# A second pair of score banks while an FFN's norm is made, and the norm's transposes in the bank of the turned outputs

### Which function is being tuned?

```python
n = rms_norm(h, attn_norm_g[l])
proj = jnp.einsum('bsd,de->bse', n, w_in[l])
q, k, v, xr, gr = jnp.split(proj, [...], axis=-1)
...
# per block of queries, for each of 4 heads
s1 = jnp.einsum('bhqd,bhkd->bhqk', q1_blk, k1) * scale + bias
s2 = jnp.einsum('bhqd,bhkd->bhqk', q2_blk, k2) * scale + bias
attn = jax.nn.softmax(s1, axis=-1) - lam * jax.nn.softmax(s2, axis=-1)
o = jnp.einsum('bhqk,bhkd->bhqd', attn, v)
...
o = rms_norm(o, subln_g) * (1.0 - lambda_init)
y_lru = bidirectional_rglru_group(xr, gr, ...)
mixed = jnp.concatenate([y_attn, y_lru], axis=-1)
h = h + jnp.einsum('bse,ed->bsd', mixed, w_out[l])
n2 = rms_norm(h, ffn_norm_g[l])
g = jnp.einsum('bsd,df->bsf', n2, w_gate[l])
up = jnp.einsum('bsd,df->bsf', n2, w_up[l])
h = h + jnp.einsum('bsf,fd->bsd', jax.nn.silu(g) * up, w_down[l])
return rms_norm(h, final_norm_g)
```

### What does the change do?

Between the last output projection of an FFN and its gate matmuls, scores may go to `ps_f` as well (`spare_from` to `spare_to`), every second step, with waits for what used those banks last. The norm's transposes no longer open one of the FFN's banks but go to `ps_t`, which grows from half a bank to a whole one. The last transposes come 7 steps after the last output projection instead of 4, a unit's turn one step later (which also puts off the start of an FFN), and the finish of a block's last tile moves into the next FFN's program on VectorE.

```diff
 def turn_step(u):
-    return close_step(u) + (10 if u < NH else 5)
+    return close_step(u) + (10 if u < NH else 6)
 
 
 def turned_step(u):
 
 
 def slot(k, g):
-    return k.ps_f if g < FFN_FROM and g % 2 else k.ps_s
+    return k.ps_f if k.in_f[g] else k.ps_s
 
 
 def block(i):
     def scores(g):
         u, kt = divmod(g, NT)
         h, _ = UNITS[u]
-        if g > FFN_FROM:
-            pe.wait_ge(k.s_p, g)
-        elif g >= 2:
-            pe.wait_ge(k.s_p, g - 1)
+        spare = g < FFN_FROM or k.spare_from <= g < k.spare_to
+        k.in_f[g] = spare and g > 0 and not k.in_f[g - 1]
+        if k.in_f[g] and newest[0] is not None:
+            pe.wait_ge(k.s_free, max(newest[0], newest[1]) + 1)
+        before = last_scores[k.in_f[g]]
+        if before is not None:
+            pe.wait_ge(k.s_p, before + 1)
+        last_scores[k.in_f[g]] = g
         if kt == 0:
             pe.wait_ge(k.d_q[u % 2], 16 * (u // 2 + 1))
         for w in range(2):
         pe.wait_ge(k.s_on, u + 1)
         if u:
             pe.wait_ge(k.s_mixa, u)
+        if k.turned_norm is not None:
+            pe.wait_ge(k.s_free, k.turned_norm + 1)
+        k.turns = u + 1
         for s in range(4):
             t = pe.transpose(out=k.ps_t[:, s, :], in_=k.on[:, s, :], identity=k.ident[:])
         t.then_inc(k.s_tro, 1)
 
-    k.at, k.bank, k.last = {}, {}, {}
+    k.at, k.bank, k.last, k.in_f = {}, {}, {}, {}
+    k.spare_from, k.spare_to = 0, 0
+    k.turned_norm, k.turns = None, 0
+    last_scores = {False: None, True: None}
     newest = [None] * 4
 
     def open_bank(r):
         b = min(free, key=lambda n: -1 if newest[n] is None else newest[n])
         if newest[b] is not None:
             pe.wait_ge(k.s_free, newest[b] + 1)
-        elif b < 2:
-            pe.wait_ge(k.s_p, FFN_FROM)
-        else:
+        if b < 2 and last_scores[True] is not None:
+            pe.wait_ge(k.s_p, last_scores[True] + 1)
+        elif b >= 2:
             pe.wait_ge(k.s_p, NSTEP)
         newest[b] = r
         k.bank[r] = (k.ps_f if b < 2 else k.ps_s)[:, b % 2, :]
                 k.last[load(i, "out", eh, n2)] = r
 
         def turn_norm(s):
-            while k.step < k.at[use(i, "O", s, 1)] + (4 if s == 3 else 5):
+            while k.step < k.at[use(i, "O", s, 1)] + (7 if s == 3 else 5):
                 yield None
             r = use(i, "T", s)
-            bank = open_bank(r).bitcast(BF16).rearrange("p (j q) -> p j q", j=DC)
+            bank = k.bank[r] = k.ps_t
+            pe.wait_ge(k.s_mixa, k.turns)
+            if k.turned_norm is not None:
+                pe.wait_ge(k.s_free, k.turned_norm + 1)
+            k.turned_norm = r
             pe.wait_ge(k.s_nb2, 4 * i + s + 1)
             for j in range(DC):
                 m = pe.transpose(out=bank[:, j, :], in_=k.nb2[s % 2][:, j * P:(j + 1) * P], identity=k.ident[:])
         yield from turn_norm(0)
         yield from out_projection(3, 0)
         yield from out_projection(3, 1)
+        k.spare_from, k.spare_to = k.step + 1, NSTEP
         for s in range(1, 4):
             yield from turn_norm(s)
-        while k.step < k.at[use(i, "T", 3)] + 2:
+        k.spare_to = k.at[use(i, "T", 3)] + 2
+        while k.step < k.spare_to:
             yield None
         pe.wait_ge(k.s_free, use(i, "T", 3) + 1)
         for h in range(2):
         i, h = divmod(u, NH)
         mix_free(u)
         dve.wait_ge(k.s_tro, u + 1)
-        dve.tensor_scalar(out=k.mix[i % 2][:, h, :], in0=k.ps_t[:].rearrange("p s q -> p (s q)"),
+        dve.tensor_scalar(out=k.mix[i % 2][:, h, :], in0=k.ps_t[:, 0:4, :].rearrange("p s q -> p (s q)"),
                           scalar1=k.cst[:, CC_SG:CC_SG + 1], scalar2=None, op0=ALU.mult).then_inc(k.s_mixa, 1)
 
     def far_bias(h):
         r = use(i, "T", s)
         dve.wait_ge(k.s_ffn, r + 1)
         dve.tensor_tensor(out=k.mix[i % 2][:, :, s * P:(s + 1) * P],
-                          in0=k.bank[r].bitcast(BF16).rearrange("p (j q) -> p j q", j=DC),
+                          in0=k.bank[r][:],
                           in1=k.prm[:, PC_G2:PC_G2 + DC].unsqueeze(2).to_broadcast([P, DC, P]), op=ALU.mult).then_inc(k.s_free, 1)
 
     def finish(i, s):
                 for n2 in range(2):
                     yield k.at[use(i, "O", s, n2)]
                     out_tile(i, s, n2)
+                if i and s == 0:
+                    yield k.at[use(i - 1, "D", 1, 1, 3)] + 4
+                    finish(i - 1, 3)
                 if s:
                     yield k.at[use(i, "O", s - 1, 1)] + 4
                     scale(i, s - 1)
             for s in (1, 2):
                 yield k.at[use(i, "T", s)]
                 keep_norm(i, s)
-            yield k.at[use(i, "O", 3, 1)] + 3
+            yield k.at[use(i, "O", 3, 1)] + 5
             scale(i, 3)
             yield k.at[use(i, "T", 3)]
             keep_norm(i, 3)
                         if h == 1 and n2 == 1 and s:
                             yield k.at[use(i, "D", 1, 1, s - 1)] + 4
                             finish(i, s - 1)
-            yield k.at[use(i, "D", 1, 1, 3)] + 4
-            finish(i, 3)
+        yield k.at[use(NB - 1, "D", 1, 1, 3)] + 4
+        finish(NB - 1, 3)
 
     far_bias(0)
     d = ffns()
             k.ps_s = psum(st, "s", [P, 2, TB])
             k.ps_f = psum(st, "f", [P, 2, TB])
             k.ps_o = psum(st, "o", [P, 3, TB])
-            k.ps_t = psum(st, "t", [P, 4, P], BF16)
+            k.ps_t = psum(st, "t", [P, DC, P], BF16)
             pe_weave(k, pe)
             sp_weave(k, sp)
             pool_weave(k, pool)
```

### What did one profiled run look like?

One profiled execution on the slowest core, in us unless ns is written; L12 is line 12 of the kernel. 1 busy time (PEld: TensorE's weight loads), 2 busy tenths in 40 slices (PEclk: granted clock), 3 DMA queues, 4 the chain that ended last, 5 costly groups with the idle time before them and its releaser, 6 DMA issues.

```text
span 2565.4 us, 49871 instructions; the slowest of 8 cores (2544.3 to 2565.4 us)
## 1 busy us (share of the span) xinstructions
PE 2362.7 (92%) x17046; PEld 1223.9 (48%) x17046; DVE 1267.2 (49%) x1804; ACT 1624.7 (63%) x1959; POOL 236.9 (9%) x381
## 2 busy tenths in 40 slices
PE   6998994898999899989998999899999999999798
PEld 2443441554555455545554555455545554555343
DVE  4788784335444544454445444544445444444533
ACT  3888887997656665666567656655566666656311
POOL 0311311001000100010002000200010001000100
PEclk9999997999999999999999999999989999999899
DMA  9444654584552533252325232523343334323544
GB/s 171 138 135 141 155 138 161 96 168 106 121 125 82 163 99 100 75 165 86 103 85 163 83 106 86 151 83 93 97 132 97 94 103 136 108 91 102 148 124 135
DMA packets 315001, 304.30 MB, mean 119 GB/s; under 512 B 12804, under 2 KB 277636, under 8 KB 313768
## 3 DMA queue, kind: packets, MB, share of 16 engines
q1 hardware_dynamic: 307592, 275.78, 36.4%
q0 software_dynamic: 7072, 25.17, 6.6%
q10 hardware_dynamic: 96, 0.16, 0.0%
HBM read 275.88 MB, written 69.75 MB: 135 GB/s over the span
## 4 chain that ended last, share of the span: by engine, by line
PE 65%; ACT 6%; issue 5%; DVE 5%; DMA 1%; POOL 1%; DVEq 0%; ACTq 0%; SPq 0%; POOLq 0%
PE ps_f L976 22%; PE ps_o L900 14%; PE ps_f L989 11%; PE ps_s L885 10%; ACT sb_PT L1073 4%; PE ps_f L952 4%; PE ps_s L976 2%; ACT sb_P L1068 1%; DVE sb_oo L1148 1%; PE ps_s L989 1%; DVE sb_PT L1137 1%; DVE sb_hblk L1220 1%; PE ps_f L966 0%; DMA out<-sb_hblk 0%; PE ps_t L909 0%
## 5 line engine op out<-in xcount | busy, mean ns | idle before, releaser
L1073 ACT ACTIVATE sb_PT<-ps_s,sb_farb 128x1024 bf16<-128x1024 f32 x781 | 874.2, 1119 | 530.4 <-PE ps_s L885 527.0
L976 PE MATMUL ps_f<-sb_mix,sb_wr 128*128 128x512 bf16 x2640 | 663.7, 381 | 14.4 <-DVE sb_actT L1285 11.3
L900 PEld LDWEIGHTS ps_o<-sb_Vt,sb_PT 128*128 128x128 bf16 x8192 | 542.9, 99 | 244.5 <-issue 59.3
L900 PE MATMUL ps_o<-sb_Vt,sb_PT 128*128 128x129 bf16 x8192 | 649.9, 223 | 8.5 <-DVE sb_oo L1148 5.1
L885 PE MATMUL ps_s<-sb_q,sb_kT 64*128 64x512 bf16 x1906 | 377.4, 391 | 65.6 <-DMA sb_q<-q_s 29.2
L976 PEld LDWEIGHTS ps_f<-sb_mix,sb_wr 128*128 128x128 bf16 x2640 | 218.6, 97 | 330.7 <-issue 141.0
L989 PE MATMUL ps_f<-sb_wr,sb_actT 128*128 128x512 bf16 x1300 | 326.0, 382 | 0.0
L1137 DVE TENSOR_TENSOR sb_PT<-sb_P,sb_strip 128x1024 bf16<-128x1024 f32 x184 | 224.5, 1225 | 183.8 <-ACT sb_P L1068 174.7
L1279 DVE SCALAR_TENSOR_TENSOR sb_tg<-sb_tg,ps_f 128x512 f32<-128x512 f32 x165 | 113.2, 686 | 388.2 <-ACT sb_tg L1091 388.2
L315 PE MATMUL ps_pj<-sb_nT,sb_w_in 128*128 128x512 bf16 x1024 | 261.7, 397 | 19.2 <-ACT sb_Vt L387 11.2
L1220 DVE TENSOR_TENSOR sb_hblk<-sb_hblk,ps_f 128x512 f32<-128x512 f32 x177 | 121.1, 685 | 310.3 <-PE ps_f L989 222.9
(11 more groups left out here) (118 smaller groups left out, 1807.1 us busy)
## 6 DMA issues: line engine op xcount, KB each, us to landing
sb_wr<-w_gate_b SPq DMA_DIRECT2D x88, 512.0 KB, 4.4
sb_wr<-w_up_b SPq DMA_DIRECT2D x88, 512.0 KB, 5.4
sb_wr<-w_down_b SPq DMA_DIRECT2D x80, 512.0 KB, 3.7
sb_xt<-x SPq DMA_DIRECT2D x32, 512.0 KB, 6.2
sb_wr<-w_out_b SPq DMA_DIRECT2D x32, 512.0 KB, 5.5
sb_hblk<-x SPq DMA_DIRECT2D x32, 512.0 KB, 4.5
out<-sb_hblk SPq DMA_DIRECT2D x32, 512.0 KB, 5.0
sb_A<-a_s SPq DMA_DIRECT2D x32, 256.0 KB, 3.9
```

Source lines behind the costliest of these rows:

```text
L900: m = pe.matmul(out_region(k, r), lhsT=k.PT[g % NPT][:, w, s * P:(s + 1) * P], rhs=k.Vt[:, kt, h, 0:129], start=(kt == 0 and r % 3 == 0), ...
L976: m = pe.matmul(bank, lhsT=w[:, j, f % 2 * P:(f % 2 + 1) * P], rhs=mix[:, j, :], start=(j == 0), stop=(j == DC - 1))
L1073: act.activation(out=k.PT[g % NPT][:], in_=slot(k, g)[:], func=AF.Exp, bias=k.farb[:, h, side:side + 1]).then_inc(k.s_p, 1)
```

### What were the times without the change?

| | before |
|---|---|
| median of 3 runs | 2558.7 us |
| profiled execution | 2566.7 us (span of its slowest core 2565.4 us) |
| TensorE busy | 2362.7 us, 92% |
| ScalarE busy | 1624.7 us, 63% |
| VectorE busy | 1267.2 us, 49% |
| granted TensorE clock, cores | 0.966 to 0.977 |

### What did the forecast say?

TensorE was taken to bound the kernel wherever it has both scores and FFN work. From 2559 us, 32 us for shorter steps and 5 us for turn and clock came off, giving 2522 us, 2503 to 2546 in 8 of 10 cases.

### What happened to the run time?

Change in run time: -1.3%.

| | before | after |
|---|---|---|
| lowest run | 2558.1 us | 2522.3 us |
| ratio, 95% interval | | 0.9868 (0.9826 to 0.9911) |
| slowest core's span in the profile | 2565.4 us | 2520.9 us |
| TensorE busy | 2362.7 us (92%) | 2333.2 us (93%) |
| granted TensorE clock, cores | 0.966 to 0.977 | 0.978 to 0.981 |

The kernel became 1.3% faster, some 34 us.

The account below looks back on a forecast made before the run.

Parts of the forecast that it names:

- Ten steps without FFN work shrink from 17.4 to 12.8 us, 32 us over seven FFNs: At the seam and around the norm, a second bank pair leaves steps exponential-bound at 1.12 us: 4.6 us saved per FFN.
- the 1.6 us put in for squares: Estimated ScalarE time for squares, included in the 12.8 us forecast for the ten steps without FFN work.
- 5 us for the hidden turn and a better clock: Turned outputs' 12.4 us wait for VectorE mostly hides behind FFN work reaching over the seam; fuller TensorE keeps its clock better.
- About nine steps in the norm and one at the seam; no FFN work added: Step count after the change: the norm grows three steps longer at the seam's expense, from six and four in the fourth FFN.
- The shared bank makes TensorE wait for VectorE in program order: Norm transposes share a bank with turned outputs, delaying scores; net 3 us per FFN gives about 2583 us; over 2% slower: 0.03.

### Why was the prediction right in its number and wrong in its reasons?

**The number.** The forecast was 2522 us, 37 us less; the kernel took 2522.3 us in its best run, and the ratio of 0.9868 gives 34 us less. Two errors of opposite sign made it so; the agreement is luck.

**The main cause.** Most of the gain is TensorE no longer waiting for VectorE at the ends of units (a unit is one head of one block of queries). With the turn of a unit's outputs one step later alone, and the FFN starts two steps later that follow from it, but no second pair of score banks, the kernel became 28 us faster (0.9889, against 0.9868 for the whole change). Three waits account for 23.7 us of that: the turn's for the normalised outputs (12.4 to 2.6 us), the gate and up matmuls' for the product of gate and up (11.2 to 1.9 us), the output projection's for the residual (12.8 to 8.2 us). Starting the FFNs two steps later with the turn left alone gave 17 us, so more than half of it is only where an FFN's tiles fall against VectorE's work on a closed unit. In the whole change the same three waits fell from 36.4 to 6.3 us on core 0. The scores' waits for the exponential fell from 31.3 to 17.3 us there, but waits for the shared bank, for an FFN bank that a residual still reads and for the normed tile rose from 11.1 to 29.2 us and took that back and more. Without the later turn the rest of the change still gave 25 us (0.9903): the product's wait fell to 1.0 us and the residual's to 5.7 us there too. The moved finish alone gives 8 us; the rest comes probably from the longer norm, which displaces the FFN as a later start does, but no run has it alone. The parts overlap, and their single gains must not be added.

**"Ten steps without FFN work shrink from 17.4 to 12.8 us, 32 us over seven FFNs."** This is the step that failed: steps with a second pair of banks, in the norm and at the seam (the steps in which the next FFN may not start yet), were to be bounded by the exponential alone. Norms and seams went from 128.3 us for 66 steps to 125.2 us for 74 on one core, 3 us instead of 32. If the eight extra steps are valued at the 0.87 us that a step's scores and values take in the timeline (0.32 + 0.55 us from start to start), that adds 7 us, 10 us in all. A step was priced at 1.28 us, exponential and squares included (the 1.6 us put in for squares, for which no row was given, measured 0.7 to 1.4 us in a norm). In the norms where only far tiles fall, those without a bias multiply on VectorE, it took 1.40 us, with waits for the shared bank among the steps and a ninth step on one pair; in the three norms beside near tiles it took 2.06 us. The forecast took the fourth FFN for all seven, and the long seam of twelve steps, which still has nine and only one pair, was not seen. Its own rows already spoke against that sum: all waits for the exponential were 27.2 us, less than the 32 us taken off, and they fell to 17.6 us.

**The pair itself works.** With the pair taken out and all else left, the kernel lost 31 us, 30 of them inside the norms (136.0 for 105.9 us on core 0). But the same change had made the norm longer and put its transposes into one bank, and those two cost about 26 us: the moved finish and the later turn together took 32 us off the kernel before, and with the long norm and the shared bank added, but no pair, only 6 us were left. The pair mostly pays for its own conditions. What all three add on top of the later turn is about 5 us by the ratios (0.9889 to 0.9868, with overlapping intervals) and 7 us by mean core spans. Whether a pair with the short norm would gain more was not tried.

**"5 us for the hidden turn and a better clock."** The right direction, much too small. The turn's wait did nearly vanish (12.4 to 2.8 us), and the granted clock rose a little (0.966 to 0.977 over the cores before, 0.978 to 0.981 after), but the later turn gave 28 us when measured alone. The 11.2 us of product waits and the 12.8 us of residual waits did not enter the sum, though both come from VectorE's program order and move with the FFN's start.

**"About nine steps in the norm and one at the seam; no FFN work added."** Nine in every norm, as counted. The seams became 0, 1 and 1 where they had 4, and 9 where they had 12.

**"The shared bank makes TensorE wait for VectorE in program order."** This way to a slower kernel was real: the transposes wait 19.9 us in 9 times for the bank on core 0, 7.7 us of it in the last FFN, where no attention is left to fill, and scores wait another 5.5 us in 4 times for an FFN bank that a residual still reads. It did not decide the outcome, because the pair won back more in the same norms.

### What carries over to other kernels?

When two programs are woven by step counts, a shift of one against the other by a step or two can be worth more than a new buffer: before pricing a resource, look which of the present waits come only from program order on a shared engine, and move the start alone as a test. Price a stage over all its occurrences, not over the cleanest one; here three of seven norms cost half as much again per step. Set a forecast saving beside the waits that it is to remove; here 32 us stood against 27.2 us. And when one change lengthens a stage and also speeds it up, take the two apart: here one cost about 26 us and the other gave back 31 us, and together they nearly cancelled.

### What did the runs show of the hardware that was not expected?

The same instructions got very different clocks on different cores of one execution, and it cost little. In the long seam of twelve steps, which has the same steps and banks in all three kernels, cores 4 to 7 were granted 0.59 to 0.92 of the clock with the kernel before, 0.60 to 0.95 with the later start alone, and 1.00, 1.00, 0.84 and 1.00 with the later turn; the seam took 21.5 to 23.1, 21.6 to 22.9 and 21.1 to 21.7 us. Within the kernel before, the core granted 0.92 took 21.5 us and the one granted 0.59 took 23.1 us, 1.6 us more: TensorE has idle time in these steps (11.6 of 21.1 us busy at a granted clock of 1.00), and slower matmuls mostly fill it. A pair of score matmuls takes 0.39 us at the higher level of 2.4 GHz and 0.61 us at the lower of 1.2 GHz, and these shares are means over stretches at either. Which of the waits in or ahead of the seam brings the clock down was not isolated.

The Trainium skill, "TensorE: Matmul & The Clock Gate", section "A second HAM failure mode: psum-queue depth-cycling", tells of a kernel in which cycling through PSUM banks leaves TensorE small idle times between groups of matmuls, often enough that its clock swings between the two levels. The traces agree in part: in the four norms with far tiles only, nine steps each, the granted clock was 0.72 to 0.90 with one pair and 1.00 with two. But the six-step norms of the kernel before, with one pair as well, were mostly at 1.00 (0.84 to 0.87 in three of seven).
